# Prompt attention: a new order of the steps, scores ahead of value products, search rounds on other steps

## What was changed

The steps go through tiles 2, 3 and 4, then tile 5 with half of tile 0 (two steps of 5, one of 0), then tiles 6 and 1 in turn, then the other half of tile 0 with tile 7. TensorE makes the scores of step s + 2 directly after the transpositions of step s, ahead of the value products of step s - 1. The rounds and the pieces of the masks sit on other steps. As `by_act` is the first step of tile 5, it goes from step 40 to step 24.

```diff
-    steps = [(i, h) for i in (0, 2, 3) for h in range(NH)]
-    steps += [(i, h) for h in range(NH) for i in (1, 4)]
-    steps += [(i, h) for i in (5, 6, 7) for h in range(NH)]
+    half = NH // 2
+    steps = [(i, h) for i in (2, 3, 4) for h in range(NH)]
+    steps += [x for e in range(half) for x in ((5, 2 * e), (5, 2 * e + 1), (0, e))]
+    steps += [(i, h) for h in range(NH) for i in (6, 1)]
+    steps += [x for e in range(half) for x in ((0, half + e), (7, 2 * e), (7, 2 * e + 1))]
...
-        finished = {starts[7] + h + 2: h for h in range(SPLIT_HEADS)}
+        finished = {steps.index((7, h)) + 2: h for h in range(SPLIT_HEADS)}
...
-        hosts = [starts[3] + j for j in (0, 2, 4, 6, 7)] + [starts[1] + j for j in range(1, 2 * NH - 2, 2)]
+        hosts = [starts[3] + j for j in (2, 4, 6, 7)] + [starts[4] + j for j in (0, 1, 3, 4, 6, 7)]
+        hosts += [starts[5] + j for j in (0, 3)]
...
-        for r, at_step in enumerate((starts[2], starts[2] + 4, starts[5], starts[5] + 4)):
-            for piece in range(3):
-                tails[at_step + piece] = (r, piece)
+        for r, at_steps in enumerate(((1, 3, 5), (7, 9, 11), (hosts[-1] + 3, hosts[-1] + 4, hosts[-1] + 6),
+                                      (starts[6] + 2, starts[6] + 4, starts[6] + 6))):
+            for piece, at_step in enumerate(at_steps):
+                tails[at_step] = (r, piece)
...
                 turn_probs(s)
+                if s + 2 < n_steps:
+                    scores(s + 2)
                 if s:
                     values(s - 1)
                 if s >= 2:
                     turn_out(s - 2)
-                if s + 2 < n_steps:
-                    scores(s + 2)
```

More of the change, by code:

```diff
@@ L3599, in prompt_attention_stage @@
         out_hi, out_lo = S.sem("out_hi"), S.sem("out_lo")
-        finished = {starts[7] + h + 2: h for h in range(SPLIT_HEADS)}
+        finished = {steps.index((7, h)) + 2: h for h in range(SPLIT_HEADS)}
+        assert all(steps.index((i, h)) <= steps.index((7, h)) for h in range(SPLIT_HEADS) for i in range(SEQ // P))
         NR = len(SP_TILES)
```

## The computation

```python
def dsa_block(q, qi, wi, q_pos, k_all, v_all, ki_all, topk):
    logits = jnp.einsum('bqhd,bsd->bqhs', qi, ki_all)
    score = jnp.einsum('bqh,bqhs->bqs', wi, jax.nn.relu(logits)) * IDX_SCALE
    score = jnp.where(admissible[None], score, -jnp.inf)      # key_pos <= q_pos
    _, sel = lax.top_k(score, topk)                           # topk = 256
    ...
    s = jnp.einsum('bqhgd,bqkhd->bqhgk', q, k_sel) * (HEAD_DIM ** -0.5)
    s = jnp.where(sel_valid[:, :, None, None, :], s, -jnp.inf)
    p = jax.nn.softmax(s, axis=-1)
    o = jnp.einsum('bqhgk,bqkhd->bqhgd', p, v_sel)
```

## The kernel as it stood

| what | before |
|---|---|
| time, median of 3 (lowest to highest) | 2544.37 us (2544.36 to 2551.52) |
| the profiled execution's own time | 2544.03 us |
| its span in the profile | 2542.3 us |
| TensorE busy | 2447.4 us (96%) |
| VectorE busy | 1821.4 us (72%) |
| ScalarE busy | 1131.8 us (45%) |
| first maximum of the prompt attention | 500.9 us |
| last scaling of the prompt attention | 680.1 us |

### One profiled run, no edit

How to read it: one execution, slowest core, us unless ns; L and a number is a source line. 1 busy time by engine, 2 the same in 40 slices (tenths; PEclk the granted TensorE clock), 3 DMA queues, 4 the chain that set the end, 5 groups by cost and what they waited for, 6 DMA issues and landing times. The chain is left out here.

```text
span 2542.3 us, 49366 instructions
## 1 busy us (share of the span) xinstructions
PE 2447.4 (96%) x18947; PEld 2338.8 (92%) x18978; DVE 1821.4 (72%) x3377; ACT 1131.8 (45%) x1933; POOL 108.5 (4%) x135
## 2 busy tenths in 40 slices
PE   7999988899999999999999999989999999999998
PEld 7899955577899999999999999989999999999998
DVE  6667867787557888886685586764798888667642
ACT  5567577686535343333221453553433333322221
POOL 1310033200000000000000000000000000000000
PEclk9899999999999999999999999999999999999999
DMA  6312399810122343433794423234143434459522
GB/s 212 88 51 78 113 341 376 347 70 1 34 87 69 138 146 137 146 137 124 266 313 137 130 69 115 67 96 166 52 145 138 153 138 154 135 184 341 183 90 84
DMA packets 276591, 371.91 MB, mean 146 GB/s; under 512 B 22152, under 2 KB 215946, under 8 KB 268237
## 3 DMA queue, kind: packets, MB, share of 16 engines
q1 hardware_dynamic: 264573, 294.23, 34.2%
q0 software_dynamic: 11776, 75.50, 7.9%
q10 hardware_dynamic: 80, 0.02, 0.0%
HBM read 271.07 MB, written 98.63 MB: 145 GB/s over the span
## 5 line engine op out<-in xcount | busy, mean ns | idle before, releaser
L1549 PE MATMUL ffn_acc<-trunk_x_ahead,trunk_w_hi 128*128 128x272 f32 x2464 | 466.4, 289 | 2.7 <-PEq L87 2.7
L1549 PE MATMUL ffn_acc<-ffn_x_later,ffn_w_hi_more 128*128 128x272 f32 x2112 | 396.9, 287 | 2.5 <-DVE trunk_xT L1198 1.5
L1549 PEld LDWEIGHTS ffn_acc<-trunk_x_ahead,trunk_w_hi 128*128 128x128 f32 x2464 | 385.2, 188 | 3.3 <-issue 3.3
L1549 PE MATMUL ffn_acc<-trunk_x_ahead,trunk_w_lo 128*128 128x272 f32 x1232 | 352.8, 286 | 0.0
L1549 PEld LDWEIGHTS ffn_acc<-ffn_x_later,ffn_w_hi_more 128*128 128x128 f32 x2112 | 330.8, 188 | 3.1 <-issue 3.1
L1549 PE MATMUL ffn_acc<-ffn_x_later,ffn_w_lo_more 128*128 128x272 f32 x1056 | 303.9, 288 | 0.0
L1549 PEld LDWEIGHTS ffn_acc<-trunk_x_ahead,trunk_w_lo 128*128 128x128 f32 x1232 | 232.5, 189 | 0.0
L1549 PEld LDWEIGHTS ffn_acc<-ffn_x_later,ffn_w_lo_more 128*128 128x128 f32 x1056 | 198.7, 188 | 0.0
L1440 DVE TENSOR_TENSOR trunk_xT<-ffn_acc,trunk_xT 128x544 f32<-128x544 f32 x168 | 121.5, 723 | 102.7 <-PE ffn_acc L1607 101.0
L1607 PE MATMUL ffn_acc<-trunk_x_ahead,trunk_w_hi 128*128 128x272 f32 x896 | 171.3, 289 | 3.8 <-DMA ffn_x_later<-o_kept 1.9
L940 ACT ACTIVATE ffn_w_hi_more<-trunk_w_raw 128x512 fp32r<-128x512 f32 x132 | 83.2, 631 | 159.1 <-PE ffn_acc L1549 154.5
(11 more groups left out here) (521 smaller groups left out, 6000.1 us busy)
## 6 DMA issues: line engine op xcount, KB each, us to landing
o_kept<-trunk_xT SPq DMA_DIRECT2D x96, 544.0 KB, 5.0
trunk_w_raw<-in_ffn_w_gu SPq DMA_DIRECT2D x88, 512.0 KB, 4.0
trunk_x_ahead<-o_kept SPq DMA_DIRECT2D x56, 544.0 KB, 6.7
ffn_x_later<-o_kept SPq DMA_DIRECT2D x56, 544.0 KB, 7.1
x_saved<-trunk_xT SPq DMA_DIRECT2D x24, 544.0 KB, 2.7
trunk_xT<-x_saved SPq DMA_DIRECT2D x24, 544.0 KB, 6.2
o_kept<-trunk_xT SPq DMA_DIRECT2D x32, 272.0 KB, 4.9
trunk_w_raw<-in_sg_w_in SPq DMA_DIRECT2D x16, 512.0 KB, 4.1
```

Of the source, the lines that this page charges most:

```text
L1549: last = nc.tensor.matmul(bank(2 * PAIR[p] + c)[:, 0:QC], w[:, k * P:(k + 1) * P], x(p, k)[:, c * QC:(c + 1) * QC], start=FRESH[p] and k = ...
```

## A guess before measuring

TensorE was taken to bound the last three tiles, waits for exponentials, with ScalarE near its limit, the first 40 steps. About 8 us of gap plus about 4 for pipeline filling and VectorE leave 12 of 20: 8 saved, 2536 us (2529 to 2544).

## Measured

Slower: a run takes 0.77% more time than it did.

The changed kernel took 2565.2 us (median of 4 runs, 2563.34 to 2566.34) against 2545.64 us for the kernel before beside it: a ratio of 1.0077, with a 95% interval of 1.0063 to 1.0091. It is slower by 20 us.

The account below looks back on a forecast made before the run.

Parts of the forecast that it names:

- give the maximum and the exponential one more value product of slack: Prompt attention: scores placed ahead of value products give the maximum and exponential that much more time; no separate size given.
- cost their 13 to 14 us of passes there and no wait: Short, latency-bound steps of tiles 0 and 1, moved behind tile 4 where TensorE is busy, add only their pass time.
- about 8 us of gap: Tiles 2 to 4, with ten of twelve search rounds: ScalarE's work estimated at 62 us against 54 us of passes.
- The gap to be won: First 40 steps of prompt attention: about 68 us needed, 89 taken; 20 us of gap become 12, saving 8 us.
- the part that was called full: Last three tiles, 168 blocks: 90 us needed, about 91 taken; TensorE is the bound, busy without a gap.
- The way to the other side: Packed rounds in tile 4 stall ScalarE and VectorE, later value products hold ScalarE; gap stays 20 us or grows, 2547 us.

## Afterwards

### Why the prediction was wrong

The main cause of the 20 us is VectorE's place in the chain. With the scores of step s + 2 ahead, the value product ends TensorE's turn; VectorE, which scales the outputs from tile 5 on, waits for it in program order, and its maxima, the end of the search and the masks all begin behind that wait (44.8 us of idle time ahead of the scaling, 12.2 before). With ScalarE scaling all outputs and all else of the change kept the kernel took 2551.3 us: 13.9 us less. With the value products put back ahead of the scores, VectorE's work unchanged, it took 2552.0 us. In the kernel before, ScalarE as the scaler of all steps gave 1.7 us, inside its interval. Up to 6.8 of the 13.9 us are the clock, which fell inside the stage in the changed kernel and in neither of these two runs.

- **Scores ahead of the value products were to "give the maximum and the exponential one more value product of slack": wrong, and with it 13 of the 20 us.** The scores do lie ready sooner, but the engine that reads them stands in another wait. VectorE waited 2.4 us for scores ahead of its maxima after the change (29.5 before) and 44.8 us ahead of its scaling: the wait changed its place. In the kernel before, the scores ahead alone cost 7.3 us; with ScalarE scaling too, that kernel was at 2547.5 us, level with the kernel before. Where ScalarE scaled from the start there was no gain either: with the new order tiles 2 to 4 took 59.3 us with the scores ahead and 58.1 with the value products first.
- **Tiles 0 and 1, moved behind tile 4, were to "cost their 13 to 14 us of passes there and no wait": wrong.** The work from tile 5 on took 46.6 us longer, 32 us beyond those passes. With the value products back ahead of the scores and the rest of the change kept it still took 31 us longer, so 17 of the 32 us stay with the new order and the rounds, masks and scalings that moved with it; the first part of the stage hid most of them, and that kernel took 2552.0 us, 6.3 above the kernel before. TensorE had no gap there before, but room for short steps did not follow from that. In that run TensorE waited 1.4 to 1.6 us in each group of two steps of tile 7 and one of tile 0. I read that as the two buffers of scores and probabilities: the turn of one step must cover the maximum and the exponential of the next, and a short neighbour takes its scores and its value product out of that turn. No run with more buffers tests this reading.
- **Tiles 2 to 4 were to keep about 8 us of gap, 62 us in all: borne out.** They took 59.3 us. The first part of the stage gave back 24.4 us, 14 of them by passes that moved. The gap to be won was smaller than the forecast had it, though: by the starts of the transpositions the first 40 steps had taken 83.7 us, not 89, for their 68 us of passes, so 16 us and not 20. The loss came from the part that was called full.
- **The way to the other side** was sought in the rounds packed on neighbouring steps of tile 4 and in ScalarE held at its scaling by the later value products, at 2547 us. The second half was real: with the scores ahead alone in the kernel before, ScalarE's wait for value products went from 0.3 to 10.8 us. VectorE held at its scaling, in the late steps, was not thought of. The diff says why it weighs more after the change: VectorE's share of the scalings is tied to the first step of tile 5 and went from 24 to 40 steps.

The two parts of the change make each other worse: alone they cost 6.3 and 7.3 us, together 20. The 6 us above the sum are no more than the clock's fall can have cost (6.8 us), and with either part alone the clock held 1.00 from 520 us to the end of the stage; that the clock is the whole of it is not shown. With ScalarE scaling all outputs, the whole change stands 7.5 us above the kernel before with ScalarE scaling (2551.3 and 2543.8). The waits at tile 7 point to the short steps (2.08 to 2.30 us at the last three groups, in the run with ScalarE scaling), but no run had the new order with the value products first and ScalarE as the scaler, and none had the new order with VectorE scaling only the 24 steps it scaled before, so how these 7.5 us divide stays open.

### What to carry to other kernels

Before an engine's work is put earlier, ask whether the engine that reads it can take it up earlier: in an engine that works in program order, the wait that stands ahead of the reader sets the time. That an engine is busy without a gap does not say that more work there costs only its own time: here the new order with short steps among long ones cost 17 us beyond their passes behind tile 4, and the reading is that with two buffers they shorten the turn that hides the next step's chain. When a wait is taken from one place, look in the next trace for where it stands now. With VectorE's scaling moved behind its next maximum, TensorE waited for the scaling instead (1.60 us ahead of one value product), and the kernel took 2563.0 us; with ScalarE as the scaler it took 2551.3 us.

### What the runs showed of the hardware

The clock of TensorE fell inside a stage that in the kernel before had held 1.00 from 520 us to its end. In the changed kernel TensorE had stood 1.94 us ahead of the transpositions at 580.95 and 1.16 us ahead of those at 583.54; between 583 and 589 us the granted clock was 0.50, that is 1.2 of 2.4 GHz:

```profile
586.00:587.00 1.00, 1.00 (x2) 0.41 (x2) 0.00 (x0) 0.00 (x0) 0.00 (x0) 0.50 0.00 0
```

It fell again at 596 us, behind waits of 1.40 and 0.83 us, and at 633 us, behind one of 2.10 us. The length of one wait did not decide it: behind waits of 2.03 us (ahead of 616.92) and 2.42 us (ahead of 624.72) the clock stayed at 1.00. With ScalarE scaling all outputs the changed stage still had waits of up to 2.1 us ahead of transpositions, fewer of them, and kept 1.00. The Trainium skill, page "TensorE: Matmul & The Clock Gate", section "Terms", puts the penalty at half rate at half of the throttled time. The 6.8 us (window length times what the granted clock lacked of 1, over four windows) are reckoned in that way, and the trace can't show more than this bound.

The kernel with the scaling behind the maximum spread over 14.6 us in four runs, and its clock went with it: mean granted clock 0.990 at 2555.44 us, 0.988 at 2561.61, 0.987 at 2564.47 and 0.985 at 2570.05. The kernel before spread as far in 25 runs, from 2538.51 us at 0.991 to 2553.61 at 0.986, so such a spread is no mark of the changed stage. In which stage the clock fell is on record for the profiled executions alone.
